# The RMS norm's sums on four column strips of TensorE, and a new order at the start and at the layer borders

### Which function is being tuned?

```python
def mixer_layer(x, conv_a_past, conv_c_past, lw):
    xn = rms_norm(x, norm_g)                       # x / sqrt(mean(x*x) + eps) * g
    h = jnp.einsum('bld,de->ble', xn, w_in)        # 1024 -> 13 * 1024
    a_val, a_gate, z_a, u, v, z_b, gb, gc, hc, z_c, gates = jnp.split(h, ...)
    a = a_val * jax.nn.sigmoid(a_gate)             # "glu"
    a_conv, new_a = causal_dwconv(a, conv_a_past, w_conv_a)
    a_out = jax.nn.silu(layer_norm(a_conv + b_conv_a, ln_a_g, ln_a_b)) * jax.nn.silu(z_a)
    p_a = jnp.einsum('blc,cd->bld', a_out, w_proj_a)
    vn = layer_norm(v, ln_b_g, ln_b_b)
    s = spatial_gate(u, vn, w_s, b_s)
    p_b = jnp.einsum('blc,cd->bld', s * jax.nn.silu(z_b), w_proj_b)
    ci = gc * hc
    c_conv, new_c = causal_dwconv(ci, conv_c_past, w_conv_c)
    p_c = jnp.einsum('blc,cd->bld', gb * c_conv * jax.nn.silu(z_c), w_proj_c)
    g = jax.nn.sigmoid(gates + b_gate).reshape(gates.shape[:-1] + (N_BRANCH, D_MODEL))
    m = g[..., 0, :] * p_a + g[..., 1, :] * p_b + g[..., 2, :] * p_c
    y = x + jnp.einsum('bld,de->ble', m, w_out)
    return y, new_a, new_c, vn
```

### Which lines change?

The sums: for the four large tiles the blocks 0 to 3, and then 4 to 7, are multiplied by a 32-column matrix of ones, each block into its own 32 rows of one bank. ScalarE copies the bank to fp32 (`part`), and one fp32 matmul with a 128 x 128 matrix of ones joins the four strips; each strip holds its sum 32 times, so the scale is 1/(32 D).

The sample tile: its eight `out` groups go to one bank, and one residual, one square and one step of eight sums serve all eight blocks. In the list it now comes after tile 0 and not after tile 3.

The order: at the start GpSimd loads one weight block, then the convolution states and block 1 once the first 20 tiles of x are there, and blocks 2 and 3 once all of x is. Before the layer norm two groups (`r1[3]`, `r1[4]`) move ahead of its `lnl` steps. The first group of `ub` moves ahead of the last `vb`. At the border the `glu` steps of tiles 1 and 2 are laid among the last norm steps, and those of tile 4 come before those of tile 3.

```diff
@@ order_of_work
             if c == NCH - 1:
-                w.append(("rs", lx, ti))
+                if ti < 4:
+                    w.append(("part", lx, ti))
+                    drips.extend([("gap",), ("gap",), ("rs", lx, ti)])
+                else:
+                    w.append(("rs", lx, ti))
...
-        for c in range(NCH):
-            square(0, ti, c)
-            settle(2 if c < NCH - 1 else 0)
+        for c in range(NCH if ti < 4 else 1):
+            square(0, ti, c if ti < 4 else NCH - 1)
+            settle(2 if c < NCH - 1 and ti < 4 else 0)
...
                 for c in range(2):
+                    finish(("xn", 0, ti, NCH - 1))
                     w.append(("glu", 0, c, ti))
-                    drip(NCH)
+                    drip(NCH + 2)
...
         w += [("lns", l, r) for r in range(NRES + 1)]
+        w += [r1[3], r1[4]]
         w += [("lnl", l, r) for r in range(NRES + 1)]
         w += [("lne", l, r) for r in range(NRES + 1)]
-        w += [r1[3], r1[4]]
+        w.append(r1[5])
...
         for i in range(NVB):
+            if i == NVB - 1:
+                w.append(("uz0", l))
...
-        for ti in TI:
-            for j in range(NCH):
+        for ti in (0, 4, 1, 2, 3):
+            for j in range(NCH) if ti < 4 else (NCH - 1,):
...
                 w.append(("out", l, ti, j))
                 square(l + 1, ti, j)
-                settle(3)
-                drip(4)
-            if ti >= 2:
-                glus(ti - 2)
-        for ti in (3, 4):
-            settle(0)
-            drip(8)
-            glus(ti)
+                settle(2)
+                drip(2)
+            if ti == 2:
+                glus(0)
+        if l + 1 < DEPTH:
+            for ti in (1, 2):
+                for c in range(2):
+                    finish(("xn", l + 1, ti, NCH - 1))
+                    w.append(("glu", l + 1, c, ti))
+                    if ti == 1 and c == 0:
+                        settle(0)
+                    else:
+                        drip(3)
+            glus(4)
+            glus(3)
@@ tensor
-                group(s, ("o", l, j // 4), (j % 4) * 128, SZ[ti], [tile_(m3, kk, ti) for kk in range(NCH)], (Dv["resid"], s))
+                if ti < 4:
+                    group(s, ("o", l, j // 4), (j % 4) * 128, SZ[ti], [tile_(m3, kk, ti) for kk in range(NCH)], (Dv["resid"], s))
+                    continue
+                b = bank(s, (Dv["resid"], s))
+                for j in range(NCH):
+                    wi = wname[("o", l, j // 4)]
+                    pe.wait_ge(w_ok[wi % NRING], wi)
+                    for kk in range(NCH):
+                        ins = mm(b[:, j * NSTOK:(j + 1) * NSTOK], lhsT=wring[wi % NRING][:, kk, (j % 4) * 128:(j % 4) * 128 + 128], rhs=tile_(m3, kk, 4),
+                                 start=(kk == 0), stop=(kk == NCH - 1))
+                ins.then_inc(psum_full.sem, psum_full.tick(s))
...
-                ins = mm(banks[s[:3]][:, 0:n], lhsT=onesb[:, :], rhs=q[:, 0:n], start=(c == 0), stop=(c == NCH - 1))
+                if ti < 4:
+                    for j in range(4):
+                        ins = mm(banks[s[:3]][32 * j:32 * j + 32, 0:n], lhsT=onesb[:, 0:32], rhs=tmpQ[(lx, ti, c - 3 + j)][:, 0:n], start=(c == 3),
+                                 stop=(c == NCH - 1), tile_position=(0, 32 * j))
+                else:
+                    for kk in range(NCH):
+                        ins = mm(banks[s[:3]][:, 0:n], lhsT=onesb[:, :], rhs=q[:, kk * n:kk * n + n], start=(kk == 0), stop=(kk == NCH - 1))
                 ins.then_inc(psum_full.sem, psum_full.tick(s))
+            elif k == "rs" and s[2] < 4:
+                _, lx, ti = s
+                pe.wait_ge(A["xpart"], (lx, ti))
+                mm(banks[("ones", lx, ti)][:, 0:512], lhsT=ones32[:, :], rhs=tmpR[(lx, ti)][:, 0:512], start=True, stop=True).then_inc(
+                    psum_full.sem, psum_full.tick(("sum", lx, ti)))
@@ gpsimd
-        for i in range(NRING):
-            load(i)
+        load(0)
+        p.e.memset(onesb[:], 1.0)
+        p.e.memset(ones32[:], 1.0).then_inc(pool_const.sem, pool_const.tick("ones"))
+        p.wait_ge(x_back[NHOME - 1], (0, NHOME - 1))
+        states(0)
+        load(1)
+        taps(0)
+        p.wait_ge(x_back[home(3, NCH - 1)], (0, NX - 1))
+        load(2)
+        load(3)
```

More of the change, by code:

```diff
@@ L268, in order_of_work @@
         if ti == 0:
-            drip(2 * NCH)
+            drip(2 * NCH + 3)
     for l in range(DEPTH):
@@ L330, in order_of_work @@
         w += [("lns", l, r) for r in range(NRES + 1)]
+        w += [r1[3], r1[4]]
         w += [("lnl", l, r) for r in range(NRES + 1)]
         w += [("lne", l, r) for r in range(NRES + 1)]
-        w += [r1[3], r1[4]]
+        w.append(r1[5])
         pend = None
-        between = {(0, 1): r1[5:6], (1, 1): r1[6:7], (2, 1): r1[7:10]}
+        between = {(0, 1): r1[6:7], (1, 1): r1[7:8], (2, 1): r1[8:10]}
         for c in range(NCH):
@@ L585, in home, with sumbank @@
         return (ti * NCH + c) % NHOME
+    def sumbank(lx, ti):
+        return STB + (ti if lx == 0 else (0, 2, 3, 4, 1)[ti]) % 2
     def vrows(i):
@@ L742, in tensor @@
                 _, l, c, ti = s
-                if c == 0 and ti == 0:
-                    nb[0] = 4
                 n = SZ[ti]
                 rhs = [tile_(xn3, kk, ti) for kk in range(NCH)]
-                group(("uz",) + s, ("zb", l, c // 4), (c % 4) * 128, n, rhs, (A["usilu"], s))
+                if c or ti:
+                    group(("uz",) + s, ("zb", l, c // 4), (c % 4) * 128, n, rhs, (A["usilu"], s))
+                group(("uu",) + s, ("u", l, c // 4), (c % 4) * 128, n, rhs, (Dv["u1"], s))
                 if c == 0 and ti == 0:
                     spatial(pe, bank, l, NVB - 1)
-                group(("uu",) + s, ("u", l, c // 4), (c % 4) * 128, n, rhs, (Dv["u1"], s))
+            elif k == "uz0":
+                nb[0] = 4
+                first = ("ub", s[1], 0, 0)
+                group(("uz",) + first, ("zb", s[1], 0), 0, SZ[0], [tile_(xn3, kk, 0) for kk in range(NCH)], (A["usilu"], first))
             elif k == "out":
@@ L760, in tensor @@
                 n = SZ[ti]
-                if c == 0:
-                    bank(s[:3], (A["xrs"], (lx, ti, 0)), STB + ti % 2)
-                if lx == 0 and ti == 0 and c == 0:
+                if ti < 4 and c % 4 < 3:
+                    continue
+                if c == 3 or ti == 4:
+                    bank(s[:3], (A["xrs"], (lx, ti, 0)), sumbank(lx, ti))
+                if lx == 0 and ti == 0 and c == 3:
                     pe.wait_ge(pool_const, "ones")
@@ L841, in vspatial, with invroot @@
                 ins.then_inc(A["sgate"].sem, A["sgate"].tick((l, i, h)))
+        def invroot(lx, ti, scale):
+            n, rs = SZ[ti], tmpR[(lx, ti)]
+            act(out=rs[:, 0:n], in_=banks[("ones", lx, ti)][:, 0:n], func=AF.Ln, bias=epsc[:, 0:1], scale=scale).then_inc(
+                A["xrs"].sem, A["xrs"].tick((lx, ti, 0)))
+            a.wait_ge(A["xrs"], (lx, ti, 0))
+            act(out=rs[:, 0:n], in_=rs[:, 0:n], func=AF.Exp, scale=-0.5).then_inc(A["xrs"].sem, A["xrs"].tick((lx, ti, 1)))
         a.wait_ge(pool_const, "eps")
@@ L861, in scalar @@
                     elif l:
-                        a.wait_ge(psum_full, ("out", l - 1, 4, NCH - 1))
+                        a.wait_ge(psum_full, ("out", l - 1, 3, NCH - 1))
                 a.wait_ge(psum_full, s)
@@ L960, in scalar @@
                 n = SZ[ti]
-                q, prev = tmpQ.turn((lx, ti, c), (psum_full, ("ones", lx, ti, c)))
+                q, prev = tmpQ.turn((lx, ti, c), (psum_full, ("ones", lx, ti, c | 3)))
                 a.wait_ge(prev)
@@ L970, in scalar @@
                     a.wait_ge(Dv["resid"], ("out", lx - 1, ti, c))
-                act(out=q[:, 0:n], in_=xtile(ti, c), func=AF.Square).then_inc(A["xsq"].sem, A["xsq"].tick((lx, ti, c)))
-            elif k == "rs":
+                if ti < 4:
+                    src = xtile(ti, c)
+                else:
+                    n, src = NCH * NSTOK, xs[:, :, :].rearrange("p c t -> p (c t)")
+                act(out=q[:, 0:n], in_=src, func=AF.Square).then_inc(A["xsq"].sem, A["xsq"].tick((lx, ti, c)))
+            elif k == "part" or (k == "rs" and s[2] == 4):
                 _, lx, ti = s
@@ L976, in scalar @@
                 a.wait_ge(prev)
-                if lx and ti < 2:
+                if lx and ti in (0, 4):
                     a.wait_ge(Dv["sums"], (lx - 1, NCH - 1, ST - 1))
                 a.wait_ge(psum_full, ("ones", lx, ti, NCH - 1))
[L980 to L983, removed]
+                if ti < 4:
+                    act(out=rs[:, 0:n], in_=banks[("ones", lx, ti)][:, 0:n], func=AF.Copy).then_inc(A["xpart"].sem, A["xpart"].tick((lx, ti)))
+                else:
+                    invroot(lx, ti, 1.0 / D)
+            elif k == "rs":
+                _, lx, ti = s
+                a.wait_ge(psum_full, ("sum", lx, ti))
```

(24 more changed lines are left out.)

### What does the profiler show before the change?

The page is one execution under the profiler, slowest core; times in us unless marked ns, Lnnn a source line. Parts: engine busy times, 40 slices in busy tenths (PEclk is TensorE's granted clock), DMA queues, the critical chain, the costliest instruction groups (busy, mean ns, idle before and its releaser), DMA issues.

```text
span 4260.7 us, 69037 instructions; the slowest of 8 cores (4250.9 to 4260.7 us)
## 1 busy us (share of the span) xinstructions
PE 4143.7 (97%) x24096; PEld 1934.6 (45%) x24096; DVE 2363.7 (55%) x4777; ACT 1412.7 (33%) x2499; POOL 310.3 (7%) x332
## 2 busy tenths in 40 slices
PE   5999999999999999999999999999999999999998
PEld 2444444444444444444444444444444444444444
DVE  4774554554577365455557726545446672754545
ACT  4453122422345312242234521233233552124223
POOL 1200000000220000000021000000002100000000
PEclk9999999999999999999999999999999999999999
DMA  9933333225792223222678222323267722331224
GB/s 174 195 90 41 39 52 56 52 40 100 175 205 55 40 31 68 40 55 37 144 156 201 35 40 30 68 40 72 40 159 156 171 36 35 49 65 23 53 40 151
DMA packets 291618, 353.11 MB, mean 83 GB/s; under 512 B 16592, under 2 KB 239952, under 8 KB 284368
## 3 DMA queue, kind: packets, MB, share of 16 engines
q0 software_dynamic: 192960, 149.04, 25.4%
q1 hardware_dynamic: 98320, 199.66, 16.8%
HBM read 426.87 MB, written 79.72 MB: 119 GB/s over the span
## 4 chain that ended last, share of the span: by engine, by line
PE 94%; DMA 2%; ACT 1%; DVE 1%; issue 1%; SPq 0%; DVEq 0%; ACTq 0%
PE bank L630 84%; PE bank L733 6%; PE bank L656 2%; DMA mbuf<-asc 1%; PE bank L767 1%; PE bank L792 1%; DVE xn L1201 1%; DMA S<-x 0%; DMA stg<-x 0%; PE bank L679 0%; PE bank L682 0%; PE bank L668 0%; ACT ab L819 0%; SPq L1435 0%; PE bank L775 0%
## 5 line engine op out<-in xcount | busy, mean ns | idle before, releaser
L630 PE MATMUL bank<-xn,wring 128*128 128x512 bf16 (+1 forms) x15360 | 2855.9, 343 | 11.6 <-DVE tmpA L1309 7.7
L630 PEld LDWEIGHTS bank<-xn,wring 128*128 128x128 bf16 x15360 | 1297.9, 98 | 1491.8 <-issue 75.9
L630 PE MATMUL bank<-S,wring 128*128 128x512 bf16 (+1 forms) x3520 | 702.4, 342 | 0.0
L936 ACT ACTIVATE tmpA<-bank,colh 128x512 f32<-128x512 f32 (+1 forms) x480 | 294.4, 613 | 1009.5 <-PE bank L630 1002.5
L1139 DVE SCALAR_TENSOR_TENSOR tmpA<-tmpA,bank 128x512 f32<-128x512 f32 (+1 forms) x320 | 190.2, 594 | 488.9 <-PE bank L630 488.7
L630 PEld LDWEIGHTS bank<-S,wring 128*128 128x128 bf16 x3520 | 302.6, 98 | 332.4
L1372 POOL DMA_DIRECT2D wring<-w_in x152 | 134.5, 890 | 3117.2 <-PE bank L630 2631.6
L1135 DVE SCALAR_TENSOR_TENSOR mbuf<-tmpA,bank 128x512 bf16<-128x512 f32 (+1 forms) x160 | 94.8, 594 | 357.3 <-PE bank L630 357.3
L630 PE MATMUL bank<-mbuf,wring 128*128 128x512 bf16 (+1 forms) x1280 | 252.1, 343 | 0.0
L733 PE MATMUL bank<-wring,xn 128*128 128x512 bf16 (+1 forms) x1088 | 244.7, 379 | 0.0
L1142 DVE TENSOR_TENSOR mbuf<-tmpA,mbuf 128x512 bf16<-128x512 f32 (+1 forms) x320 | 191.7, 599 | 34.9 <-DVE tmpA L1139 2.1
(11 more groups left out here) (118 smaller groups left out, 2953.5 us busy)
## 6 DMA issues: line engine op xcount, KB each, us to landing
wring<-w_in POOLq DMA_DIRECT2D x56, 1024.0 KB, 10.3
wring<-w_in POOLq DMA_DIRECT2D x96, 512.0 KB, 10.7
mbuf<-asc SPq DMA_DIRECT2D x128, 260.0 KB, 8.9
xsc<-S SPq DMA_DIRECT2D x72, 256.0 KB, 10.0
S<-xsc SPq DMA_DIRECT2D x72, 256.0 KB, 9.2
asc<-ab SPq DMA_DIRECT2D x32, 520.0 KB, 6.8
ysc<-mbuf SPq DMA_DIRECT2D x32, 512.0 KB, 10.9
S<-ysc SPq DMA_DIRECT2D x28, 512.0 KB, 11.6
```

Source lines behind the costliest of these rows:

```text
L630: ins = mm(b[:, 0:n], lhsT=W[:, k, col0:col0 + 128], rhs=rhs[k], start=(k == 0), stop=(k == NCH - 1))
L936: act(out=g[:, 0:n], in_=banks[s][:, 0:n], func=AF.Tanh, bias=colh[:, l % 2, j, br:br + 1], scale=0.5).then_inc(A["gate"].sem, A["gate"].t ...
```

### How long did it take before?

| what | value |
|---|---|
| median of 3 runs | 4386.67 us |
| lowest and highest of the 3 | 4260.22 and 4961.62 us |
| the profiled execution's own time | 4262.25 us |
| its span (slowest core, core 3) | 4260.7 us |
| TensorE busy | 4143.7 us, 97% |
| VectorE / ScalarE / GpSimd busy | 2363.7 / 1412.7 / 310.3 us |
| mean granted TensorE clock of the core | 0.991 |
| the norm's sums, L767: 200 matmuls | 68.5 us busy, 76.7 us idle before them |

### Did it help?

Run time went up by 0.64%.

The changed kernel is slower by 0.64%: ratio 1.0064 to the kernel before, 95% interval 1.0034 to 1.0093. It took 4285.42 to 4288.14 us, the kernel before 4259.90 to 4262.25 us.

What follows compares the result with a forecast made beforehand. TensorE was taken to bound the kernel, busy for 4143.7 of 4260.7 us. Savings of 13 + 20 + 33 + 6 + 5 = 77 us gave 4183 us, 8 times in 10 between 4155 and 4220.

Steps and rivals of the forecast that it cites:

- TensorE's work: At the sums of five norms: column strips and fp32 joins save 2.6 us per norm, 13 us in all.
- The start: Before the first tiles: holding back three of four weight blocks brings x about 20 us earlier; 20 us counted.
- The borders: At three layer borders: sample tile's norm leaves the end; 8 us idle and 3 us clock each, 33 us.
- The end: At the kernel's end, where 15.1 us are idle: 6 us counted as saved.
- The layer norm's wait: Wait for the layer norm's variance, 7.7 us: two groups put in front of it, 5 us counted as saved.
- The alternative that the prediction named: At the norms' joins: twenty joins each wait about 3 us for ScalarE's copy.
- The prediction's bad case: Late weight blocks stall the third channel block about 30 us, joins wait, half the border gain is lost: about 4290 us.

### Why was the prediction wrong?

The forecast was 4183 us, 77 us less than the kernel before; the time rose by 26 us instead.

**The main cause.** The kernel is slower because the sum of a norm is now joined by a step that stands too late in the list: that place costs 61 us. The step that failed: the prediction's sum charged each join with 0.592 us of TensorE's work, 2.4 us per norm, and put its way through ScalarE and its place in the list at nothing. The new sums have a second half: ScalarE copies the strips, TensorE joins them, and only then can ScalarE form the inverse root and VectorE scale the tile. The list puts this half at the tail of the queue of small steps, behind projections that themselves wait for an earlier tile. Every engine takes its steps in the list's order, so the half waits with them. The Trainium skill says of TensorE ("TensorE: Matmul & The Clock Gate", Step-by-step: what each phase is for) that only weight loads are pulled ahead and that the "MATMULs themselves stay in program order"; the trace agrees, as the join whose input was ready at 1110.0 us ran at 1121.3 us, behind a group that waited until 1116.2 us. With copy and join left out, and with them part of the sum, but the root left at the join's place the kernel took 4272.7 us; with the root and the scalings behind it moved up, directly behind the sums, and nothing else changed, 4211.4 us. So the place costs those 61 us, and the copy and the join themselves 12 to 18 us. At the three borders alone the place is worth 394.0 - 343.5 = 50.5 us. With full matmuls and no second half, in the same new order, the kernel took 0.9887 of the time before; with the new sums alone, in the old order, 1.0059.

Step by step, by the profiled spans: the new order with full matmuls takes 26.8 us off (4260.7 to 4233.9), the strips with the root directly behind them another 24.1 (to 4209.8), the root at the join's place adds 61.3 (to 4271.1), and copy and join add 15.5 (to 4286.6). The 61.3 us compare two kernels on one chip. The other terms are less sure, as the kernel before took from 4260 to 4283 us beside these runs.

**TensorE's work: forecast 13 us saved, the rows give 4.** The fp32 matmul was priced at 0.592 us from a group of 32 rows. The kernel has only 16 such matmuls there, each recorded as two rows: 16.3 us / 16 = 1.02 us. Among fed matmuls a join takes 0.87 us. A group of four strips among fed matmuls takes 0.33 us, not 0.25. A full matmul takes 0.216 us: 32 in a row take 7.07 us and 16 take 3.62, and (7.07 - 3.62) / 16 = 0.216. So 160 x 0.216 = 34.6 us fall away and 40 x 0.33 + 20 x 0.87 = 30.6 us come in. The strips alone save 21 us by this; the runs with strips and no join against full matmuls gave 24 us by their profiled spans and 6 us by their ratios to before. The same page of the Trainium skill, in its table under "Why this matters for your kernels", has three column tiles of 512 columns at 2.38 times the speed; four gave 4 x 0.216 / 0.33 = 2.6 times here.

**The start: forecast 20 us, the stretch became 2.3 us shorter.** x did come earlier: the last transfer of x that the chain of waits goes through landed at 29.4 us, where it was 56.6. This view is the chain of waits of the changed kernel at the start (start us, us, what):

```profile
18.36 11.01 DMA S<-x
29.41 0.04 issue
29.46 0.64 ACT tmpD L1026
30.09 0.14 issue
30.23 0.62 PE bank L802 x4
30.85 5.25 PE bank L648 x16
36.10 0.87 PE bank L811 x2
37.04 1.28 ACT L889
38.34 0.70 ACT tmpR L889
```

The join (L811) of tile 1 comes behind a `glu` step of 5.25 us here too, then a table load of 1.28 us, and the loop repeats per tile: the last strips of a tile start at 30.2, 46.0 and 62.9 us, 16 to 17 us apart. The Trainium skill ("ScalarE: Activation LUTs", What ACT_TABLE_LOAD costs) gives 1283 ns for such a load, and the rows agree. It adds a drain of about 1380 ns to every switch, which the rows don't show: in the view of the layer norm further down, the exponentials end at 1321.55 us and the load that follows them starts at 1321.57 us. With the old sums in the new order the start took 98.2 us, 12.9 less than in the kernel before: the early x is worth something only if the norm's steps keep pace with it. With strips, no join and the root directly behind its sums it took 96.1 us.

**The borders: forecast 33 us saved, 18.1 us lost.** The step said that the end of the border would no longer hold the sample tile's norm. It doesn't, but a tile of 512 tokens now comes last, its norm is eight scalings of about 0.7 us and more squares, and the prediction asked only what left the end, not what took its place. This could have paid: in the changed kernel with the join and half the scalings of tile 3 moved ahead of tile 2's projections the borders took 368.2 us, against 382.8 before and 400.9 after, and with the old sums in the new order 358.4 us.

**The end: forecast 6 us saved, 1.0 measured.** Its last join also stands between the last strips and the root. With the old sums in the new order the end took 77.3 us, 3.9 less than in the kernel before.

**The layer norm's wait: forecast 5 us saved, 4.0 us lost.** Two projection groups were moved ahead of it. The 7.7 us for VectorE are gone, but 11.7 us for ScalarE (L981) stand in three layers, 3.90 us each where it was 2.46 to 2.81. In that place ScalarE works off the layer norm's logarithms and exponentials, with a table load at either end, before it drains the bank of the group moved ahead:

```profile
1315.23 1.28 ACT L952 ACT_TABLE_LOAD   x1
1316.53 2.80 ACT L952 ACTIVATE mbuf<-mbuf,epsc 128x512 f32<-128x512 f32 x5
1319.23 2.32 ACT L956 ACTIVATE mbuf<-mbuf 128x512 f32<-128x512 f32 x5
1321.57 1.28 ACT L981 ACT_TABLE_LOAD   x1
```

No run undid this part alone, but it goes with the order and not with the sums: the wait for ScalarE is 11.7 us with the old sums in the new order too, and absent with the new sums in the old order, where 7.4 us for VectorE stand. The same holds for the 5.5 us between the spatial gate and the first `out`: 3.7 us are idle time, in which a wait for ScalarE of 1.42 us in each layer, at the first projection behind the last spatial gate, is new. It too stands with the old sums in the new order and not with the new sums in the old order; the rest of the 5.5 us is open.

**What was right.** The changes of order do shorten the kernel, by 27 us in the profiled spans (4260.7 to 4233.9 with the old sums), and a ratio of 0.9887 with an interval of 0.9846 to 0.9929, where the forecast had 64 us for them. The borders gave 24.4 of 33 us, the start 12.9 of 20 and the end 3.9 of 6, 41.2 in all; the stages between took 14.3 us more than in the kernel before. The alternative that the prediction named, joins that wait 3 us each for the copy, is seen with the new sums in the old order (28.6 us in 17 waits) but not in the changed kernel (1.7 us in two). The prediction's bad case, about 4290 us, lies near the measured 4287 us by luck: it was added up from such joins, 60 us, and from weight blocks that come 30 us late, and the changed kernel's list of waits has no wait of TensorE for a weight block.

### What carries over to other kernels?

When a reduction on TensorE is split into partial sums and a join, count the way and not only the columns: each join adds a copy and a matmul between the last input and the first use, and in an in-order program it needs a place where its input is ready and nothing ahead of it waits. Put the join ahead of the first group that may wait, with the consumers of its result, or keep the form without a join, which with the new order made the fastest of the kernels here that compute the whole sum. And when the last piece of a stage is moved, price the piece that becomes last.

### What did the runs show that was not expected?

- A row count in the view by line is not a count of matmuls for fp32: 20 joins are 40 rows and 22.8 us, 1.14 us each with the slow stretches, 0.87 us when fed.
- Short waits cost twice. After 4.45 us of idle time 16 matmuls took 5.30 us rather than 3.62, and the granted clock from 1120.00 to 1145.43 us of the changed kernel was 0.80, a mean of its two levels, 1.2 and 2.4 GHz.
- From 1060.00 to 1120.00 us, the stretch that the prediction read, the changed kernel looks better than before: 54.07 us busy where it was 50.30, clock 0.97 where it was 0.94. Its longest wait and the slow matmuls lie behind the window's edge, in the second row. Stretches of two kernels are to be cut at the same work, not at the same times. Busy time by stretch, changed kernel:

```profile
1060.00:1120.00 60.00, 54.07 (x251) 22.90 (x249) 33.64 (x69) 23.50 (x36) 3.51 (x4) 0.97 0.94 231
1120.00:1145.43 25.43, 16.76 (x90) 7.34 (x89) 9.70 (x31) 6.33 (x10) 0.68 (x1) 0.80 0.08 20
```
